# Issue order of the expert gathers: down and up rows of a step alternately in fours

## The chip, the cores and the metric

The kernel runs on one core of one Trainium2 chip. The metric is device microseconds (us) of one execution; the time of the kernel before is the median of three runs.

## What is computed

One inference step of a decoder layer for a prompt of 512 tokens and 8 samples: two sequence mixers (an S5 and a Mamba-2 branch) and, after them, a channel mixer named PEER that retrieves experts. Only PEER touches the change. In float32 throughout, and cut to what matters:

```
for a block of 128 tokens xb (128 x 1024):
    s = scores of 8 heads x 2 halves x 128 keys
    16 best of each half, then the 16 best of their 256 sums  ->  eidx (128, 8, 16), fv
    g = softmax(fv)
    u = expert_down[eidx]                       # one row of 1024 per token, head and place
    act = gelu(sum_d u * xb) * g
    v = expert_up[eidx]                         # the same places of the other table
    out = sum over heads and places of act * v
```

Four such blocks of prompt tokens and one of the samples: 512 + 8 tokens x 8 heads x 16 places, each with one row of 4 KB from each of the two tables (16384 x 1024).

## The kernel before, in words

The last stage, `stage_peer` (L1728 on), holds the whole channel mixer, and beside it the other half of the prompt's front work ("late" work: projections, convolution, the state-space scan, the output projection), cut into beats that each engine takes from a generator (`next(late, None)`) at fixed places between its expert work.

The expert work is cut into **units** (one head of one block of 128 tokens: 32 of them, and one of the samples) and **steps** (half a unit: 8 of its 16 places; the samples are one step). There are 65 steps. For each step:

- VectorE finds the unit's indices ahead of time (`topk`, L2666; its last instruction, L2705, raises `s_top`).
- GpSimd issues eight indirect DMAs of **down rows** (`gather_down`, L2014, L2031): 128 rows of 4 KB, 512 KB each, into slots of a ring of 10, of 12 from step 36 on. Before every second one it waits until VectorE is done with the slots (`s_uused`); at the first step of a unit it also waits for `s_top`.
- VectorE makes eight dot products of them (`products`, L2707, L2715), waiting for each landing. After the first step of a unit comes `topk` of the next unit, after the second nothing of the kind.
- ScalarE takes the gelu, VectorE the weight, TensorE turns four steps' weights (`turned`) and ScalarE spreads them into the stationary matrix Z (`spread`).
- GpSimd issues eight indirect DMAs of **up rows** (`gather_up`, L2034, L2054), four steps behind the down rows (`LAG`), into 8 slots. Before the first and the fifth it waits until TensorE has added up the same half of the step before (`s_vused`); every fourth step also for the turned indices (`s_idxT`).
- TensorE adds up four of them at a time (`add`, L2360, matmuls L2376; L2384 for the samples), waiting for the landings of the four. Its order in step n is: two beats of late work, `add(n - 4, 0)`, two beats, `add(n - 4, 1)`.

All 1,040 gathers go through one DMA queue of GpSimd, in the order of issue; SyncE's queue moves the weights of the late work beside them until about 1340 us. After the last up rows of a block VectorE closes it (`close`, L2732: L2735 and L2737), which reads the sums in PSUM; the first `add` of the blocks that begin at prompt steps 32 and 48 waits for the close of the block before (`s_blkrd`). The up rows are placed by a table: `at_step[n]` is `[n - 4]`, but the up rows of step 0 come at step 1, and at the last step (64) come the up rows of the last five steps.

Of the kernel before, what the change touches and what calls it, by code (L numbers as in the profile page):

```python
# [1722 lines left out]
GATE = 8  # L1723
LAG = 4
VR = 8


def stage_peer(nc, mem, sem, ps, A, O, mod_d, keep_d, scale_d, integers):  # L1728
# [77 lines left out]
    S = 2 * NU  # L1806
# [7 lines left out]
    MORE = 2 * PH * 2 + 4  # L1814
# [13 lines left out]
    at_step = {n: [n - LAG] for n in range(LAG, NSTEP)}  # L1828
# [39 lines left out]
    for tile in in_turn:  # L1868
        name, i, j = tile
# [33 lines left out]
    def last_of(name, i):  # L1903

        return made[name, i, tiles_of.get(name, 2) - 1]
# [5 lines left out]
    def V_at(n, j):  # L1911

        r, b = V_rows[n][j]
        return last_twelve[b] if r else rows[b]
# [7 lines left out]
    with nc.Block() as block:  # L1922
# [81 lines left out]
        @block.gpsimd  # L2004
        def _(pool):
            G = nc.gpsimd
            link = Link(pool, s_pc)
            link(G.memset(Z, 0.0))  # L2008
            link(G.memset(sel, 0.0))
            link(G.affine_select(out=sel, in_=sel, compare_op=ALU.not_equal, fill=1.0, base=0,  # L2010
                                 pattern=[[0, 2 * PH], [-1, NS]], channel_multiplier=1))
            G.iota(iotai, pattern=[[1, TOPK]], base=0, channel_multiplier=0).then_inc(s_const, 1)

            def gather_down(n):  # L2014

                g = steps[n]
                u = unit_at[g]
                if g == S or g % 2 == 0:
                    pool.wait_ge(s_top, u + 1)
                    pool.sem_inc(s_gatep, 1)  # L2020
                if n == MORE:
                    pool.wait_ge(t_mm, last_of("Q", PH - 1))
                    pool.sem_inc(s_gatep, 1)
                for j in range(GATE):
                    i = GATE * n + j
                    if j % 2 == 0 and U_free[i + 1] is not None:
                        pool.wait_ge(s_uused, U_free[i + 1] + 1)
                        pool.sem_inc(s_gatep, 1)
                    k = (g % 2) * GATE + j
                    at = idxS[:, j:j + 1] if g == S else idx[u % 2][:, k:k + 1]  # L2030
                    G.indirect_dma_start(U[i], None, down, bass.IndirectOffsetOnAxis(ap=at, axis=0))\  # L2031
                        .then_inc(s_U[U_sem[i][0]], 16)

            def gather_up(n):  # L2034

                g = steps[n]
                if g != S and g % 4 == 0:
                    pool.wait_ge(s_idxT, g // 4 + 1)
                    pool.sem_inc(s_gatep, 1)
                for j in range(VR):  # L2040
                    r, b = V_rows[n][j]
                    if r and V_before[n, j] is None:
                        if j % 2 == 0:
                            pool.wait_ge(s_uused, GATE * NSTEP - 12 + b + 2)
                            pool.sem_inc(s_gatep, 1)
                    elif j % 4 == 0 and V_before[n, j] is not None:
                        m, k = V_before[n, j]
                        pool.wait_ge(s_vused, 2 * m + 1 + k // 4)
                        pool.sem_inc(s_gatep, 1)
                    if g == S:  # L2050
                        at = idxS[:, j:j + 1]
                    else:
                        at = idxT[(g // 4) % 2][:, VR * (g % 4) + j:VR * (g % 4) + j + 1]
                    G.indirect_dma_start(V_at(n, j), None, up, bass.IndirectOffsetOnAxis(ap=at, axis=0))\  # L2054
                        .then_inc(s_V[r][b], 16)

            for n in range(NSTEP):
                gather_down(n)
                for m in at_step.get(n, ()):
                    gather_up(m)  # L2060

        @block.scalar
        def _(act):
# [945 lines left out]
```

## Time and profile before

| what | us |
|---|---|
| median of three runs | 2028.26 (2025.93 to 2031.54) |
| profiled execution, its own time | 2033.01 |
| its span, first to last instruction | 2031.2 |
| GpSimd busy | 1059.3 (1,104 instructions) |
| VectorE busy | 1377.2 |
| TensorE busy | 1236.7 |

The span is that of the profiled execution; the sums below are made against its own time. A row of a timeline gives start, duration, engine, line, operation, tiles and, in brackets, how long the engine was idle before and what ended that. L2031 is a down gather, L2054 an up gather. The duration of a gather on GpSimd (POOL) is that of its issue alone; when its data are there stands in the rows "DMA to landing".

### The profile page before, as it was taken

How to read it: one execution, taken by the hardware profiler on the slowest of the kernel's cores; microseconds unless marked ns; L12 is line 12 of the kernel's file. 1: busy time of each engine (PE TensorE's matmuls, PEld its weight loads, DVE VectorE, ACT ScalarE, POOL GpSimd, SP SyncE). 2: the span in 40 equal slices, each digit the busy share in tenths (PEclk: the TensorE clock that was granted, in tenths of full speed). 3: DMA queues.
4: the chain of work that ended last, by engine and by line, in shares of the span. 5: the costliest groups of instructions: out<-in, count | busy, mean ns of one | idle time of the engine just before them, and what ended most of it. 6: DMA issues, size and time to landing. Idle time of an engine off the chain costs nothing.

```text
span 2031.2 us, 20955 instructions
## 1 busy us (share of the span) xinstructions
PE 1236.7 (61%) x6679; PEld 733.5 (36%) x6679; DVE 1377.2 (68%) x3357; ACT 432.3 (21%) x924; POOL 1059.3 (52%) x1104
## 2 busy tenths in 40 slices
PE   5999998598678777666376758822325323222344
PEld 3766666466556445444153325500001000000000
DVE  3999932666778655678866675667777776777631
ACT  4113443512333212233100112201101110110000
POOL 1022210001636655666655665667776777777773
PEclk9999999799788888787698869965666556566557
DMA  9366663556989999999999999999999999999996
GB/s 300 118 207 199 209 229 86 199 187 216 398 313 385 402 396 396 404 402 400 409 397 398 381 405 391 393 401 410 394 409 364 408 409 410 410 409 409 399 409 248
DMA packets 260312, 696.11 MB, mean 343 GB/s; under 512 B 23727, under 2 KB 109831, under 8 KB 259103
## 3 DMA queue, kind: packets, MB, share of 16 engines
q0 software_dynamic: 149760, 545.33, 68.2%
q1 hardware_dynamic: 109330, 148.91, 21.9%
q8 instruction: 54, 0.88, 0.2%
q10 hardware_dynamic: 1112, 0.53, 0.1%
q14 instruction: 56, 0.46, 0.1%
HBM read 685.74 MB, written 9.08 MB: 342 GB/s over the span
## 4 chain that ended last, share of the span: by engine, by line
DMA 29%; POOL 15%; PE 11%; DVE 10%; issue 9%; ACT 1%; DVEq 1%; POOLq 0%; ACTq 0%
DMA arena<-in_expert_up_dram,rows 21%; POOL arena L2054 8%; DMA arena<-in_expert_down_dram,expert 8%; POOL arena L2031 7%; PE ps L2376 6%; DVE arena L2715 5%; PE ps L2408 3%; PE ps L2384 1%; DVE arena L2762 1%; PE ps L2587 1%; DMA arena<-in_expert_up_dram,sample 1%; PE ps L1502 0%; DVEq L2656 0%; DVE arena L2663 0%; DVE arena L2662 0%
## 5 line engine op out<-in xcount | busy, mean ns | idle before, releaser
L2715 DVE CUSTOM_DVE_ANT_0 arena<-arena,ps 128x1024 f32<-128x1024 f32 x512 | 612.2, 1219 | 282.2 <-DMA arena<-in_expert_down_dram,expert 271.7
L2376 PE MATMUL ps<-arena 128*32 128x512 f32 x2048 | 369.6, 857 | 619.3 <-DMA arena<-in_expert_up_dram,rows 619.3
L2054 POOL DMA_INDIRECT arena<-in_expert_up_dram,rows x512 | 490.6, 958 | 304.5 <-issue 142.5
L2031 POOL DMA_INDIRECT arena<-in_expert_down_dram,expert x512 | 492.1, 961 | 209.8 <-issue 144.7
L2376 PEld LDWEIGHTS ps<-arena 128*32 128x32 f32 x2048 | 75.3, 137 | 844.7 <-issue 843.0
L2408 PE MATMUL ps<-arena 128*128 128x264 f32 (+1 forms) x1344 | 331.7, 407 | 32.1 <-ACT arena L2113 20.2
L2408 PEld LDWEIGHTS ps<-arena 128*128 128x128 f32 x1344 | 268.1, 203 | 104.0 <-issue 22.5
L736 PE MATMUL ps<-arena 128*128 128x256 f32 (+1 forms) x640 | 156.4, 401 | 0.8 <-ACT arena L541 0.8
L736 PEld LDWEIGHTS ps<-arena 128*128 128x128 f32 x640 | 123.4, 197 | 35.8 <-issue 13.6
L2074 ACT ACTIVATE arena<-arena 128x8 f32<-128x8 f32 x65 | 13.5, 208 | 576.7 <-DVE arena L2715 576.5
L470 POOL TENSOR_TENSOR arena<-arena 128x512 f32<-128x512 f32 x16 | 20.6, 1287 | 181.2 <-DVE arena L1111 181.2
L2008 POOL MEMSET arena<- 128x1024 f32 x1 | 1.0, 956 | 107.8 <-POOLq L2978 107.8
L2074 ACT ACT_TABLE_LOAD x43 | 55.2, 1283 | 0.8
L2587 PE MATMUL ps<-arena 128*128 128x256 f32 (+1 forms) x192 | 44.7, 390 | 0.0
L2084 ACT ACTIVATE arena<-ps 32x32 f32<-32x32 f32 x64 | 13.8, 216 | 144.9 <-PE ps L2356 138.1
L2715 DVE DVE_READ_ACCUMULATOR2_ANT arena<- 128x1 f32 x520 | 43.0, 83 | 0.0
L2069 ACT ACT_TABLE_LOAD x32 | 41.1, 1283 | 1.4 <-PEq L2978 0.9
L2069 ACT ACTIVATE arena<-arena 128x16 f32<-128x16 f32 x33 | 10.1, 307 | 146.2 <-DVE arena L2683 146.2
L2735 DVE TENSOR_TENSOR arena<-ps,arena 128x1024 f32<-128x1024 f32 (+1 forms) x4 | 4.9, 1219 | 53.6 <-PE ps L2376 53.1
L2663 DVE MAX8 arena<-arena 128x8 f32<-128x128 f32 (+1 forms) x99 | 33.6, 339 | 7.3
L2587 PEld LDWEIGHTS ps<-arena 128*128 128x128 f32 (+1 forms) x192 | 29.8, 159 | 17.8 <-issue 8.4
L1354 PE MATMUL ps<-arena 128*128 128x256 f32 x128 | 30.4, 403 | 7.5 <-DVE arena L1436 7.5
(472 smaller groups left out, 1764.8 us busy)
## 6 DMA issues: line engine op xcount, KB each, us to landing
arena<-in_w_in_dram SPq DMA_DIRECT2D x42, 1024.0 KB, 17.4
arena<-in_w_ada_dram SPq DMA_DIRECT2D x32, 512.0 KB, 5.9
arena<-in_w_query_dram SPq DMA_DIRECT2D x16, 1024.0 KB, 17.0
arena<-in_w_ada_dram SPq DMA_DIRECT2D x8, 1024.0 KB, 18.0
arena<-in_w_ada_final_dram SPq DMA_DIRECT2D x16, 512.0 KB, 4.9
arena<-in_expert_down_dram,expert POOLq DMA_INDIRECT x512, 12.5
arena<-in_expert_up_dram,rows POOLq DMA_INDIRECT x512, 12.3
out_dram<-arena SPq DMA_DIRECT2D x13, 512.0 KB, 3.3
```

The lines of the kernel that those rows point to most:

```text
L470: G.tensor_tensor(sr, part[0], part[1], ALU.subtract).then_inc(s_sr, 1)
L736: last = mm(ps[:, 5 + n % 2, 0:wd], w, hA[:, k, 0:wd], start=(k == 0), stop=(k == KD - 1))
L1354: last = mm(ps[:, 4 + m % 4, 0:HA], brw[:, k, m * P:(m + 1) * P], cv[:, k, 0:HA], start=(k == 0), stop=(k == KD - 1))
L2031: G.indirect_dma_start(U[i], None, down, bass.IndirectOffsetOnAxis(ap=at, axis=0))\
L2054: G.indirect_dma_start(V_at(n, j), None, up, bass.IndirectOffsetOnAxis(ap=at, axis=0))\
L2069: SE.activation(w[par], fv, ACT.Exp, bias=ssum[:, 1:2], accum_out=ssum[:, 0:1]).then_inc(s_exp, 1)
L2074: SE.activation(gel[n % 2], dots[n % 2], ACT.Gelu).then_inc(s_gelu, 1)
L2376: last = mm(ps[32 * j:32 * j + 32, c, :], Z[:, j, m, :], V_at(n, 4 * half + j)[:, c * 512:(c + 1) * 512], start=(p % 4 == 0 and m == 0), s ...
L2408: last = mm(ps[:, bank[name, i, j], 0:n], weights(name, i)[:, k, j * P:(j + 1) * P], moving[:, k, 0:n], start=(k == 0), stop=(k == (3 if f ...
L2587: last = mm(ps[0:n, 2 + i, 0:256], mg[:, k, part], weights("wo", j)[:, k, :], start=(k == 0), stop=(k == KD - 1))
L2663: done(V.max(vals[:, 8:16], rep))
L2715: V.tensor_tensor_reduce(U[i], U[i], row, 1.0, 0.0, ALU.mult, ALU.add, dots[n % 2][:, j:j + 1]).then_inc(s_uused, 1)
```

## The change

GpSimd's two functions take the range of rows that they issue, and the loop over the steps calls them with 0 to 3 and then 4 to 7. In a step with the up rows of one step the order is now four down, four up, four down, four up, where it was eight down, eight up. The last step keeps its eight down rows ahead of the forty up rows; steps without up rows keep theirs. The waits at the head of each function stay with its first row.

```
-            def gather_down(n):
+            def gather_down(n, js):
...
-                if g == S or g % 2 == 0:
+                if (g == S or g % 2 == 0) and js[0] == 0:
                     pool.wait_ge(s_top, u + 1)
...
-                if n == MORE:
+                if n == MORE and js[0] == 0:
...
-                for j in range(GATE):
+                for j in js:
...
-            def gather_up(n):
+            def gather_up(n, js):
...
-                if g != S and g % 4 == 0:
+                if g != S and g % 4 == 0 and js[0] == 0:
                     pool.wait_ge(s_idxT, g // 4 + 1)
...
-                for j in range(VR):
+                for j in js:
...
+            fours = (range(0, 4), range(4, 8))
             for n in range(NSTEP):
-                gather_down(n)
-                for m in at_step.get(n, ()):
-                    gather_up(m)
+                ups = at_step.get(n, ())
+                for js in fours:
+                    gather_down(n, js)
+                    if len(ups) == 1:
+                        gather_up(ups[0], js)
+                if len(ups) > 1:
+                    for m in ups:
+                        gather_up(m, range(VR))
```

## Rows read from the trace of the kernel before

**Rows 1.** The page, part 2: busy tenths of the DMA engines in 40 slices.

```profile
DMA  9366663556989999999999999999999999999996
```

**Rows 2.** Stretches: engines' busy time (instructions), PEclk, DMA share, GB/s.

```profile
560.00:580.00 20.00, 13.52 (x48) 11.12 (x48) 18.85 (x48) 7.80 (x18) 6.47 (x7) 0.74 0.91 311
...
590.00:610.00 20.00, 18.64 (x107) 13.11 (x105) 13.34 (x44) 7.22 (x19) 6.13 (x7) 1.00 0.79 270
...
660.00:1310.00 650.00, 449.53 (x2402) 276.66 (x2405) 442.74 (x1068) 140.74 (x272) 404.69 (x424) 0.83 1.03 398
...
1550.00:1580.00 30.00, 22.48 (x71) 4.46 (x69) 22.82 (x61) 6.50 (x13) 16.38 (x17) 0.73 0.90 329
1580.00:2000.00 420.00, 134.54 (x760) 30.73 (x760) 270.53 (x637) 37.44 (x80) 311.30 (x328) 0.62 1.03 408
```

**Rows 3.** Timeline from 1838 to 1885 us, VectorE and GpSimd: one unit.

```profile
1850.85 1.22 DVE L2715 CUSTOM_DVE_ANT_0 arena<-arena,ps 128x1024 f32<-128x1024 f32 x1 [10.30 <-DMA arena<-in_expert_down_dram,expert]
...
1859.79 1.22 DVE L2715 CUSTOM_DVE_ANT_0 arena<-arena,ps 128x1024 f32<-128x1024 f32 x1
...
1871.50 0.17 DVE L2705 CAST expert<-arena 128x16 uint32<-128x16 f32 x1
...
1879.84 0.94 POOL L2031 DMA_INDIRECT arena<-in_expert_down_dram,expert  x1 [0.30 <-issue]
```

**Rows 4.** GpSimd's waits, 660 to 1310 us: total, times, longest.

```profile
POOL arena L2054 <- PE ps L2376: 116.1, 35, 6.9
```

**Rows 5.** Gathers by line in four stretches: issue durations (ns), and issue to landing.

```profile
L2031 POOL DMA_INDIRECT arena<-in_expert_down_dram,expert x1: 932/932/932, 601.4 to 601.4; - x1
...
DMA to landing us min/median/max: 4.4/4.4/4.4
...
L2054 POOL DMA_INDIRECT arena<-in_expert_up_dram,rows x213: 932/937/2920, 659.2 to 1305.7; - x107
...
DMA to landing us min/median/max: 8.3/13.7/19.5
...
L2054 POOL DMA_INDIRECT arena<-in_expert_up_dram,rows x6: 932/936/1319, 1559.3 to 1567.4; - x6
...
DMA to landing us min/median/max: 4.8/5.7/6.0
...
L2054 POOL DMA_INDIRECT arena<-in_expert_up_dram,rows x8: 933/937/940, 1848.9 to 1857.6; - x8
...
DMA to landing us min/median/max: 12.1/12.2/12.3
```

**Rows 6.** Timeline around 1201 us: end of a top-k, first gather that needs it.

```profile
1200.71 0.17 DVE L2705 CAST expert<-arena 128x16 uint32<-128x16 f32 x1
...
1202.23 0.93 POOL L2031 DMA_INDIRECT arena<-in_expert_down_dram,expert  x1 [0.30 <-DVE arena L2715]
```

**Rows 7.** Timelines of GpSimd and TensorE from 588 to 602 us.

```profile
588.25 0.94 POOL L2031 DMA_INDIRECT arena<-in_expert_down_dram,expert  x1 [0.30 <-issue]
601.41 0.93 POOL L2031 DMA_INDIRECT arena<-in_expert_down_dram,expert  x1 [12.22 <-DVE arena L2715]
...
597.76 1.92 PE L2376 MATMUL ps<-arena 128*32 128x512 f32 x16
```

**Rows 8.** Timelines of TensorE and GpSimd from 1548 to 1567 us: the samples.

```profile
1548.74 16.21 PE L2384 MATMUL ps<-arena 128*8 128x512 f32 x31 [12.31 <-DMA arena<-in_expert_up_dram,sample]
...
1559.32 0.93 POOL L2054 DMA_INDIRECT arena<-in_expert_up_dram,rows  x1 [6.83 <-PE ps L2384]
...
1566.18 0.94 POOL L2054 DMA_INDIRECT arena<-in_expert_up_dram,rows  x1 [2.21 <-PE ps L2384]
```

**Rows 9.** Timeline from 1374 to 1384 us: last product, close, next add.

```profile
1374.90 1.22 DVE L2715 CUSTOM_DVE_ANT_0 arena<-arena,ps 128x1024 f32<-128x1024 f32 x1
...
1376.05 1.22 DVE L2735 TENSOR_TENSOR arena<-ps,arena 128x1024 f32<-128x1024 f32 x1
...
1380.13 3.63 PE L2376 MATMUL ps<-arena 128*32 128x512 f32 x16 [13.31 <-DMA arena<-in_expert_up_dram,rows]
```

## The prediction, made before the changed kernel was run

> **What bounds the kernel now.** First the slices of the page: the DMA engines are busy nine tenths or more of nearly every slice from the fourteenth on, that is from about 660 us to the end [rows 1]. The change works only there and in the 160 us before. Next a table of stretches [rows 2]. A DMA share of 1.03 is what this trace shows for engines without a pause (packets overlap a little), and 660 to 1310 and 1580 to 2000 us stand at it. Two early stretches and one about the samples don't. Their lost time, by share: 560 to 580 us, (1.03 - 0.91) / 1.03 x 20 = 2.3; 590 to 610, 4.7; 1550 to 1580, (1.03 - 0.90) / 1.03 x 30 = 3.8. Together 10.8 us. Then one unit in the late part [rows 3]: eight products start from 1850.85 to 1859.79 us, one each 8.94 / 7 = 1.28 us, at the pace at which their rows land, and VectorE had waited 10.3 us for the first. GpSimd issues a gather each 0.94 + 0.30 = 1.24 us [rows 3], a little faster than 1.28. So rows pile up in the queue: issue to landing takes 12.2 us there, against 4.4 us for a gather that meets an empty queue [rows 5]. I call the difference, 7.8 us, the lead. What GpSimd loses in waits is paid only when the lead is used up.
>
> Last, GpSimd's own waits: from 660 to 1310 us it stood 116.1 us in 35 waits for TensorE before an up row [rows 4]. That looks like the place for a gain, but the shortest issue to landing of an up row there is 8.3 us [rows 5]: 3.9 us of lead were left after the worst of them. These waits cost nothing now.
>
> **The change part by part.** No instruction is added or removed: 1,040 gathers and the same semaphore waits. The order changes in 60 of 65 steps (step 1 and 5 to 63).
>
> *Waits for up slots.* An up half reuses the slots of the same half one step before; twelve other gathers lie between, before and after, so the time that TensorE has is 12 x 1.28 = 15.4 us either way. What changes is the spacing: the halves of a step now land 8 gathers apart and not 4, so that the two beats of late work between the two adds fit between the landings. Most of the 116.1 us should go. They are covered by the lead: 0 us.
>
> *Waits for down slots.* With 10 slots the least distance from a product's rows to the gather that takes their slot is 16 gathers, before and after; with 12 slots it grows from 18 to 22. 0 us.
>
> *Products and top-k.* The second four of an eight land four gathers later, 5.1 us, and with them end the products and, on the first step of a unit, the top-k that follows. Now the top-k ends at 1871.67 and the gather that needs it is issued at 1879.84: 8.2 us to spare [rows 3], 3.1 after. The tightest unit in the busy part has 1202.23 - 0.30 - 1200.88 = 1.1 us [rows 6]; it becomes a wait of about 4 us, as long as the least lead seen there, 3.9. 0 us.
>
> *The early gap.* At step 5 GpSimd issues six down rows, the sixth at 588.25, then stands 12.2 us until a product frees slots [rows 7]. Behind it wait four up rows. After the change these come ahead of the fifth down row, but they need TensorE's first add, which starts at 597.76 and takes 1.92 [rows 7]: they go at 600.0 and not earlier. So the queue gets two rows less before the gap (2.6 us of transfer) and resumes 601.41 - 600.0 = 1.4 us sooner: 1.2 us lost. Bounds: the whole 4.7 us gained, if the add comes early enough; 2.6 lost, if the restart is no sooner. I take +1, from the rows.
>
> *The samples.* Their add is slow: 31 of the 32 matmuls take 16.21 us without a pause, 8.4 a half [rows 8]. Now both halves have landed before the first is through; the next up half waits until 1559.32, the other until 1566.18, with gathers landing 4.8 to 6.0 us after issue [rows 5, 8]: no lead, and the engines run dry. After the change the second half lands 10.2 us behind the first, so either half is through about 8.4 us after its own landing, of 15.4, and 15.4 - 8.4 = 7.0 is more than 5.7, the median issue to landing there. The gap closes. It is worth at least the second wait, 2.21 - 0.30 = 1.9 us, at most 3.8 by share. I take -3.
>
> *The close of a block.* The first add of the block at prompt step 32, and at 48, waits for VectorE's close, which follows eight products. Now the products come first anyway: last product at 1374.90, close 1376.05, add 1380.13, when its rows have landed [rows 9]. After the change the four up rows land before the last four down rows, so the add waits: four landings 5.1, the last product 1.2, the close 1.3, the add 3.6, together 11.2 us after the landing of its rows. The next half must be issued 13 x 1.28 - 4.4 = 12.2 us after it, or 10.9 with the 5.7 of [rows 5]. So the lead is eaten up there, and 0 to 0.6 us are lost at each of two places. I take +0.5 for both, nearer to the 5.7, since the next row also goes into a queue that isn't empty.
>
> *The end.* The last step's 48 gathers keep their order. 0 us.
>
> Sum: +1 - 3 + 0.5 = -1.5 us on the profiled execution's own 2033.0, so 2031.5. That execution is 4.7 us above the median of the three runs, 2028.26, to which the same sum gives 2026.8.
>
> *A rule against the rows.* In the late part a gather of 128 x 4 KB lands each 1.28 us, 410 GB/s, and the whole stretch moves 408 [rows 2, 3]. The Trainium skill, DMA: Bandwidth & Descriptors, section Where 436 GB/s comes from, puts the ceiling at 435 GB/s for the ports into SBUF. At that rate a gather would take 1.20 us, an estimate from this page, less than GpSimd's 1.24, and GpSimd's waits would be the bound, which is the third rival below; the trace does not agree, by the landings 1.28 us apart.
>
> **The rivals.**
>
> *Faster, the early gap goes too.* If the first add of step 0 comes early enough, four up rows fill the gap at 590 to 610 us. For it: they are ready to be issued but for that add. Against: TensorE comes to it at 597.76 after late matmuls that the order of gathers does not touch [rows 7]. Then -3 - 4.7 + 0.5 = -7.2: 2021.1 us.
>
> *Slower, the close becomes a hole.* The sum at the close has 0.7 us to spare or 0.6 too little. If VectorE comes to these products late, each microsecond is paid in full, at both places, and by the first rows of a queue with no lead. It decides from the point where the last product ends more than about 1 us after its landing. One half late (5.1 us) costs about 4.4 at each place: -1.5 + 8.8 = +7.3, 2035.6 us. For it: after the change VectorE waits inside a step for the second four and has about 5 us less idle time ahead of the next unit. Against: it has 10.3 us of it in the unit shown [rows 3].
>
> *GpSimd is the bound.* Then the waits of [rows 4] are on the path and would go: 116.1 less 35 x 0.30 of plain issue is 105.6, so about 1923 us. Against: issue to landing of 12.2 where an empty queue gives 4.4 [rows 5], and a steady share of 1.03 [rows 2]. The sums above would all be wrong.
>
> That the change does nothing at all can be left out, as its order is followed literally by one in-order queue.
>
> **How the numbers follow.** A difference of 0.3%, 6.1 us, is about what a measurement of this kernel can tell from no change. The forecast (-1.5, by its bounds -5 to +4) has 0.63 and lies within that. The early gap has 0.2 and GpSimd as the bound 0.02, both faster; the hole at the close 0.11. The last 0.04 is for what I don't see, half of it each way. So faster 0.24, same 0.63, slower 0.13. The likeliest case alone gives 2023 to 2032; the range goes to 2018, where all 10.8 us lost now would be gone, and to 2036, the hole, and leaves out GpSimd as the bound.
>
> **What would show it.** Right: GpSimd's waits for TensorE before up rows shrink to a small part of 116.1 us between 660 and 1310, with the share still 1.03 and the end hardly moved; the stretch 1550 to 1580 comes to a share of 1.0 or more; top-k ends about 3 us before its gather in the late part; the first up gathers go at about 600.0 us; the add at prompt step 32 begins behind the close, and gathers behind it land in about 4 to 6 us. Wrong: shares under 1.0 in new stretches past 660 us, above all behind the two closes; landings at another pace than 1.28 us; or a gap at 590 to 610 us that is filled.

## The result, and the profile after

The changed kernel takes 2031.49 us (median of 20 runs, 2027.07 to 2036.28) against 2027.86 us for the kernel before in the same rounds (20 runs): a ratio of 1.002, 95% interval 1.0011 to 1.0028. The ratio compares all the runs; it is not the quotient of the two medians, which differ by 3.6 us, and the text goes by the ratio. That is about 4.1 us slower (2.2 to 5.7), inside the 0.3% and inside the range given, but a measured loss where a gain of 1.5 us was forecast. The profiled execution spans 2034.4 us. Part 2 of the page of the changed kernel, to be read beside [rows 1]:

```profile
DMA  9366664466989999999999999999999999999996
```

The seventh to ninth digits have moved, none behind them. At this resolution the late part looks as full as before. The stretches of [rows 2], and four new ones, say more (columns as there):

```profile
560.00:580.00 20.00, 13.63 (x48) 11.17 (x48) 18.79 (x47) 7.80 (x18) 6.17 (x7) 0.74 0.86 298
590.00:610.00 20.00, 19.05 (x109) 13.43 (x107) 13.01 (x42) 6.89 (x17) 6.93 (x8) 1.00 0.68 230
660.00:1310.00 650.00, 451.17 (x2383) 281.19 (x2383) 443.50 (x1069) 137.20 (x266) 400.86 (x419) 0.83 1.02 396
1240.00:1260.00 20.00, 12.21 (x57) 8.82 (x57) 13.61 (x47) 4.05 (x12) 6.22 (x7) 0.74 0.89 335
1290.00:1320.00 30.00, 21.47 (x162) 15.19 (x165) 20.06 (x58) 6.83 (x18) 17.32 (x19) 0.89 0.90 340
1380.00:1410.00 30.00, 9.69 (x48) 2.12 (x48) 27.83 (x68) 6.02 (x10) 17.12 (x19) 0.61 1.00 382
1550.00:1580.00 30.00, 18.85 (x63) 3.96 (x65) 19.07 (x41) 3.71 (x9) 19.45 (x21) 0.84 1.01 393
1580.00:2000.00 420.00, 150.69 (x760) 33.29 (x756) 276.96 (x666) 40.43 (x84) 309.54 (x326) 0.56 1.02 404
1735.00:1765.00 30.00, 10.04 (x48) 2.22 (x48) 25.56 (x67) 5.81 (x9) 16.77 (x19) 0.56 0.90 343
```

The samples' stretch (1550 to 1580) has come from a share of 0.90 to 1.01, as forecast. But 1240 to 1260 and 1290 to 1320 us stand at 0.89 and 0.90, and 1735 to 1765 us, behind the second of the two closes, at 0.90; behind the first (1380 to 1410) it is 1.00. Shares under 1.0 in new stretches past 660 us were named in the prediction as a sign of its being wrong. In the kernel before the four were full, or nearly so:

```profile
1240.00:1260.00 20.00, 16.21 (x86) 11.74 (x84) 10.45 (x18) 5.20 (x14) 14.02 (x15) 1.00 1.04 397
1290.00:1320.00 30.00, 25.84 (x188) 16.98 (x184) 17.07 (x35) 5.25 (x16) 20.22 (x22) 0.89 1.00 388
1380.00:1410.00 30.00, 12.27 (x60) 2.68 (x64) 20.49 (x53) 4.45 (x7) 20.99 (x22) 0.56 1.03 410
1735.00:1765.00 30.00, 8.90 (x48) 1.85 (x48) 23.25 (x62) 6.02 (x10) 22.98 (x23) 0.61 1.03 410
```

GpSimd's waits from 660 to 1310 us, the answer to [rows 4]:

```profile
POOL arena L2054 <- PE ps L2382: 116.3, 31, 12.2
```

116.3 us where 116.1 were: the waits have not shrunk at all, and the longest has grown from 6.9 to 12.2 us. Why the sum stays can be worked out. In these 650 us the kernel before issues 423 gathers, the changed one 419 [rows 2, and above; the first of the 424 there begins ahead of 660 us]; at 1.24 us each that is 524.5 and 519.6 us. The other 125.5 and 130.4 us GpSimd has to stand somewhere, because the DMA engines take no more. The waits for slots are back pressure: the new order moved them and did not remove them.

**The measure used below.** The first gather is issued between 488.5 and 498.0 us in the profiles, ahead of everything that the edits touch. So the kernels are compared by the time from the first gather's issue to the last one's landing, cut at the landings of six gathers (where a landing isn't in the trace, the nearest, at 1.28 us a gather). Step n from 5 on begins at gather 48 + 16 (n - 5). Times in us, from one profile of each kernel:

```
                     to 18  -310   -534   -690   -800   -850   -1039   sum
before                32.9  477.3  344.9  204.3  147.0   66.1   244.4  1516.9
changed               36.4  477.6  347.7  205.4  143.7   66.9   245.4  1523.0
step_1_only           36.8  477.6  344.5  204.2  145.5   67.0   244.5  1520.2
step_1_six_two        32.8  478.3  344.5  204.3  146.1   67.1   244.4  1517.5
from_step_5           32.5  478.6  347.6  204.8  143.7   68.3   244.7  1520.2
front_only            32.6  478.1  347.4  203.0  145.9   66.2   244.5  1517.7
front_keep            32.8  476.3  346.2  204.0  147.2   66.1   244.4  1516.9
early_keep            36.4  477.0  346.0  204.3  143.7   67.2   244.8  1519.4
closes_only           33.4  476.8  345.4  204.1  145.9   66.8   244.6  1517.1
closes_pairs          33.2  477.0  345.1  204.6  146.9   65.6   245.3  1517.8
late_only             33.5  476.6  344.9  204.4  143.8   65.8   245.7  1514.6
samples_only          32.8  477.4  344.7  204.1  144.8   66.1   244.4  1514.2
mended_but_closes     33.1  476.9  346.1  204.3  143.9   68.0   244.7  1517.1
mended                32.9  477.0  346.5  203.9  143.7   67.1   244.4  1515.5
```

Columns without an edit scatter by 1 to 2 us. Against that stand four differences: the first column where step 1 is alternated in fours (36.4 to 36.8 against 32.5 to 33.5), the third where steps 21 to 34 are (347.4 to 347.7 against 344.5 to 345.4), the fifth where the samples are (143.7 to 144.8 against 145.5 to 147.2), and less clearly the closes (fourth and sixth).

### The profile page after: what moved, and what is told of

It is laid out like the page before. It is cut to its first block, busy times and chain, and to the rows that moved or that the text cites. A ratio compares the mean times of both kernels' runs of the same rounds, so it can differ in the third digit from the quotient of the medians.

```text
span 2034.4 us, 20955 instructions
## 1 busy us (share of the span) xinstructions
PE 1263.7 (62%) x6679; PEld 740.6 (36%) x6679; DVE 1374.7 (68%) x3357; ACT 431.2 (21%) x924; POOL 1056.4 (52%) x1104
## 4 chain that ended last, share of the span: by engine, by line
DMA 24%; POOL 18%; issue 11%; PE 11%; DVE 10%; DVEq 1%; ACT 1%; POOLq 0%; SPq 0%; ACTq 0%
DMA arena<-in_expert_up_dram,rows 12%; POOL arena L2054 11%; DMA arena<-in_expert_down_dram,expert 9%; POOL arena L2031 7%; PE ps L2414 5%; DVE arena L2721 4%; PE ps L2382 4%; DMA arena<-in_w_in_dram 1%; DMA arena<-in_w_branch_b_dram 1%; DVEq L2662 1%; DVE arena L2768 1%; DMA arena<-in_expert_up_dram,sample 1%; PE ps L1502 1%; DVE arena L2669 1%; PE ps L2390 0%
## 5 line engine op out<-in xcount | busy, mean ns | idle before, releaser
L2382 PE MATMUL ps<-arena 128*32 128x512 f32 x2048 | 389.6, 900 | 549.9 <-DMA arena<-in_expert_up_dram,rows 521.6
L2054 POOL DMA_INDIRECT arena<-in_expert_up_dram,rows x512 | 489.6, 956 | 330.8 <-PE ps L2382 162.3
L2031 POOL DMA_INDIRECT arena<-in_expert_down_dram,expert x512 | 489.7, 956 | 192.5 <-issue 143.7
L2414 PE MATMUL ps<-arena 128*128 128x264 f32 (+1 forms) x1344 | 336.0, 410 | 49.2 <-ACT arena L2119 21.3
L2414 PEld LDWEIGHTS ps<-arena 128*128 128x128 f32 x1344 | 270.3, 205 | 119.5 <-ACT arena L2119 22.7
L736 PEld LDWEIGHTS ps<-arena 128*128 128x128 f32 x640 | 120.9, 193 | 34.9 <-issue 13.6
L1502 PE MATMUL ps<-arena 128*128 128x128 f32 x128 | 23.5, 340 | 38.2 <-ACT arena L2310 20.1
L2075 ACT ACTIVATE arena<-arena 128x16 f32<-128x16 f32 x33 | 10.1, 307 | 162.9 <-DVE arena L2689 162.9
L2741 DVE TENSOR_TENSOR arena<-ps,arena 128x1024 f32<-128x1024 f32 (+1 forms) x4 | 4.9, 1218 | 53.2 <-PE ps L2382 53.2
L1502 PEld LDWEIGHTS ps<-arena 128*128 128x128 f32 x128 | 20.0, 238 | 46.6 <-ACT arena L2310 23.4
```

The source lines that it names most:

```text
L736: last = mm(ps[:, 5 + n % 2, 0:wd], w, hA[:, k, 0:wd], start=(k == 0), stop=(k == KD - 1))
L1502: last = nc.tensor.matmul(ps[:, 4, (2 * b + t % 2) * P:(2 * b + t % 2 + 1) * P], self.qT[t % 2][:, b * P:(b + 1) * P], self.kT[:, t, :], s ...
L2075: SE.activation(w[par], fv, ACT.Exp, bias=ssum[:, 1:2], accum_out=ssum[:, 0:1]).then_inc(s_exp, 1)
L2382: last = mm(ps[32 * j:32 * j + 32, c, :], Z[:, j, m, :], V_at(n, 4 * half + j)[:, c * 512:(c + 1) * 512], start=(p % 4 == 0 and m == 0), s ...
L2414: last = mm(ps[:, bank[name, i, j], 0:n], weights(name, i)[:, k, j * P:(j + 1) * P], moving[:, k, 0:n], start=(k == 0), stop=(k == (3 if f ...
```

## The experiments

In all of them the loop asks, for each step, whether to alternate it:

```
+                mixed = len(ups) == 1 and (CONDITION)
-                for js in fours:
+                for js in fours if mixed else (range(GATE),):
                     gather_down(n, js)
-                    if len(ups) == 1:
+                    if mixed:
                         gather_up(ups[0], js)
-                if len(ups) > 1:
+                if not mixed:
                     for m in ups:
                         gather_up(m, range(VR))
```

Each ratio is to the kernel before in the same rounds (35 runs of it, 12 of the experiment).

### Where the change costs: step 1

GpSimd at step 1 of the changed kernel (timeline):

```profile
515.30 0.94 POOL L2054 DMA_INDIRECT arena<-in_expert_up_dram,rows  x1 [4.77 <-DVE rows L2925]
```

The up rows of step 0 need the transposed indices (`s_idxT`), which VectorE has ready only after the products of step 0. Before, eight down rows of step 1 covered that; now four do, and GpSimd stands 4.77 us, with only the rows of twelve gathers issued so far. Condition: `n == 1`, so that nothing else of the change is left.

> Alternation in step 1 alone, every other step as before. Theory A (the change loses time at single places, and gains at one): in step 1 the up rows now come after four down rows, so GpSimd stands about 4.8 us for the turned indices (s_idxT) while the queue is still short; the gathers of the next steps land about 3 us later in terms of the first gather, and that stays to the end: +3 us (2 to 4) against the kernel before. Theory B (alternation costs a little in every step, in proportion to the 60 steps that it touches, 3.6 us in all): +0.1 us.

Measured: 2029.91 us, ratio 1.0013 (1.0003 to 1.0023), first column 36.8. The complement, `n >= 5`:

> The change without step 1: alternation in steps 5 to 63. Theory A: the loss of step 1 is gone, so 3 us under the changed kernel, +0.6 us against the kernel before (-0.5 to +2). Theory B: 59/60 of the loss stays, +3.5 us.

Measured: 2029.4 us, 1.0013 (1.0001 to 1.0024), where the expectation was nearly none: first column back at 32.5, but the third at 347.6. So the loss has two sources of like size, one at step 1 and one behind step 5.

What in step 1 costs, the wait for the indices or the later second half? The dose decides: step 1 as six down, four up, two down, four up, all else in the old order.

```
+                if n == 1:
+                    gather_down(n, range(0, 6))
+                    gather_up(ups[0], range(0, 4))
+                    gather_down(n, range(6, 8))
+                    gather_up(ups[0], range(4, 8))
+                    continue
```

> Alternates step 1 alone, but as six down, four up, two down, four up (step 1 in fours measured +3.3 us from first gather's issue to last landing). Theory 1 (what step 1 costs is GpSimd's wait for VectorE's transposed indices with an empty queue, 4.8 us behind four down rows): two more down rows cover 2.5 us of it, the wait is about 2.3 us and the cost +0.5 to +1.5 us. Theory 2 (the cost is the later landing of the second four down rows, which VectorE's products and top-k wait for): with six rows first, only two are late, by the same 5.1 us, and the cost stays at +3.

Measured: 2027.21 us, 1.0007 (0.9995 to 1.0019), first column 32.8: nothing lost, less still than the first theory's +0.5 to +1.5. Of each of the two kernels the first up row (timeline) and, from the view of line L2054 there, issue to landing of the rows at that place. In fours alone:

```profile
513.17 0.94 POOL L2054 DMA_INDIRECT arena<-in_expert_up_dram,rows  x1 [4.77 <-DVE rows L2926]
```

```profile
DMA to landing us min/median/max: 4.5/5.4/5.7
```

As six and two:

```profile
511.60 0.94 POOL L2054 DMA_INDIRECT arena<-in_expert_up_dram,rows  x1 [2.28 <-DVE rows L2926]
```

```profile
DMA to landing us min/median/max: 7.3/7.3/7.6
```

The wait shrinks by the two issues put ahead of it, 2 x 1.24 = 2.48 us. After the long wait a row lands 4.5 us after issue, as in an empty queue (4.4 in [rows 5]): the engines had run dry. After the short one it is 7.3, and the rest of the wait was covered.

### Where the change costs: steps 31 and 33

ScalarE, TensorE and GpSimd of the changed kernel around 1250 us (timeline):

```profile
1246.59 0.31 ACT L2075 ACTIVATE arena<-arena 128x16 f32<-128x16 f32 x1 [5.15 <-DVE arena L2689]
...
1246.89 0.37 ACT L2310 ACTIVATE arena<-ps 128x264 f32<-128x264 f32 x1
...
1247.31 2.08 PE L1502 MATMUL ps<-arena 128*128 128x128 f32 x8 [9.67 <-ACT arena L2310]
1249.18 4.64 PE L2414 MATMUL ps<-arena 128*128 128x264 f32 x16
1253.75 1.92 PE L2382 MATMUL ps<-arena 128*32 128x512 f32 x16
...
1256.52 0.94 POOL L2054 DMA_INDIRECT arena<-in_expert_up_dram,rows  x1 [12.18 <-PE ps L2382]
```

Read from the top: ScalarE stands 5.15 us in the softmax (L2075), because VectorE's top-k (L2689) now comes after a second four that land later. Behind the softmax in ScalarE's order is the copy L2310 of the late work, which itself needs nothing of the experts. TensorE waits 9.67 us for it, does its late matmuls, and only then the add that frees GpSimd's slots. TensorE's waits from 1235 to 1320 us, before and after:

```profile
PE ps L1502 <- ACT arena L2304: 2.9, 6, 0.5
```

```profile
PE ps L1502 <- ACT arena L2310: 18.5, 6, 9.7
```

The test has two arms. One alternates steps 6 to 35 alone; the other takes the copy out from behind the softmax in the two units concerned:

```
+                early = 2 if u in (15, 16) else 0
+                for _ in range(early):
+                    next(late, None)
                 if 0 < i < len(units) - 1:
                     softmax(i + 2, (i + 1) % 2)
...
-                for _ in range(4):
+                for _ in range(4 - early):
                     next(late, None)
```

> Alternates steps 6 to 35 only. Theory 1 (in steps 31 to 33 the later top-k holds ScalarE's softmax, behind which in its order stands the copy that TensorE's late matmuls wait for, and behind those the adds): holes in the DMA share at about 1250 and 1300 us, +3 us in the time from first gather's issue to last landing against before, and no change at 1550 to 1580 us (share stays near 0.90). Theory 2 (that hole depends on the state that step 1 or 5 left): 0 +- 1 us.

Measured: 2028.02 us, 1.0011 (0.9998 to 1.0023). The same edit of ScalarE on top of the whole change:

> The changed kernel, and ScalarE makes two of its four late copies in units 15 and 16 ahead of the softmax and not behind it. Theory 1 (the holes at 1250 and 1300 us come from those copies standing behind a softmax that waits for the later top-k): TensorE's waits for ScalarE's copy there (9.7 and 6.9 us) fall under 2 us, the holes go, and the time from first gather's issue to last landing is 1520 (after 1523.0). Theory 2 (the add there is late for another reason, such as the four up rows of the second half landing 8 gathers apart): the waits move to another releaser and the measure stays at 1523 +- 1.

Measured: 2031.0 us, 1.0026 (1.0014 to 1.0038); in its profile 1519.4 from first issue to last landing, shares of 1.04 and 1.03 where the holes were, and 2.8 us as the longest of TensorE's waits for the copy. The time did not follow the profile, so the pair was made anew without step 1 and the rest:

> Alternates steps 6 to 35 only, with the two late copies of units 15 and 16 ahead of the softmax. Pair to the run that alternates 6 to 35 without it. Theory 1 (the order on ScalarE is the cause of the hole at steps 31 to 33): the 34 gathers from the 500th to the 534th, 54.5 us without it and 52.4 in the kernel before, take 52.4 +- 0.7; time the same as before within 0.1%. Theory 2 (early_keep's profile was only a lucky run): 54.5 again.

Measured: 2027.04 us, 1.0001 (0.9986 to 1.0016); the 34 gathers took 52.9 us. Stretches and TensorE's waits for the copy, steps 6 to 35 alternated without the edit of ScalarE:

```profile
1240.00:1260.00 20.00, 15.06 (x74) 11.41 (x75) 13.87 (x38) 3.40 (x12) 6.10 (x8) 0.80 0.89 322
1290.00:1320.00 30.00, 20.54 (x168) 14.21 (x168) 19.90 (x53) 5.70 (x17) 17.43 (x19) 0.89 0.90 343
```

```profile
PE ps L1502 <- ACT arena L2311: 18.6, 6, 9.7
```

With it:

```profile
1240.00:1260.00 20.00, 14.60 (x70) 9.62 (x68) 11.40 (x25) 3.47 (x9) 11.12 (x12) 0.91 1.04 394
1290.00:1320.00 30.00, 15.09 (x136) 9.03 (x128) 16.68 (x36) 4.45 (x11) 18.72 (x20) 0.76 1.03 398
```

```profile
PE ps L1502 <- ACT arena L2311: 4.1, 5, 1.5
```

Both holes and the waits come and go with ScalarE's order, with or without the rest of the change. Their price is less sharp: the third column rises by 2.7 us (347.4 to 347.7 against a mean of 344.9), and the edit takes back half of it (346.0 to 346.5 in four kernels), 1.4 us by the means, too little for the intervals of the times, which are 2 to 3 us either way. Where the other 1.3 us of that column go stays open. The 34 gathers give a higher share, 1.9 of 2.7 us: from the 500th to the 534th the seven kernels in the old order take 51.9 to 53.2 us, the three without the edit 54.5 to 55.6, the four with it 52.9 to 53.2.

### Little at the closes

Products, close, add and next up row at step 36 of the changed kernel, which adds the up rows of prompt step 32 (step 53 does it for prompt step 48); a timeline, the answer to [rows 9]:

```profile
1382.34 1.22 DVE L2721 CUSTOM_DVE_ANT_0 arena<-arena,ps 128x1024 f32<-128x1024 f32 x1
...
1383.62 1.22 DVE L2721 CUSTOM_DVE_ANT_0 arena<-arena,ps 128x1024 f32<-128x1024 f32 x1
...
1384.76 1.22 DVE L2741 TENSOR_TENSOR arena<-ps,arena 128x1024 f32<-128x1024 f32 x1
...
1386.08 6.04 PE L2382 MATMUL ps<-arena 128*32 128x512 f32 x32 [13.96 <-DVE arena L2741]
...
1390.55 0.93 POOL L2054 DMA_INDIRECT arena<-in_expert_up_dram,rows  x1 [7.69 <-PE ps L2382]
```

The add does begin behind the close, and GpSimd stands 7.69 us; up rows behind it land 5.4 to 6.0 us after issue, so the lead was just used up. At step 53 the picture is the same (8.05 us). Condition `n in (36, 53)`:

> Alternation in the two steps alone (36 and 53) whose first add waits for VectorE's close. Theory A: GpSimd waits about 8 us there for TensorE before the fifth to eighth gather behind it, the lead is used up, the DMA share falls under 0.95 in some 15 us behind each, 1 to 2 us lost at each: +2.5 us (1.5 to 4). Theory B: 2/60 of 3.6 us, +0.1 us.

Measured: 2026.18 us, 0.9992 (0.998 to 1.0003): a miss. With the next step in the old order sixteen other gathers lie between the half that is added late and the one that takes its slots, not twelve, so this kernel did not test what it was made for. `n in (36, 37, 53, 54)` does:

> Alternates steps 36, 37, 53 and 54 only, so that between the late add of each block close and the up half that needs its slots there lie 12 gathers, as in the changed kernel (36 and 53 alone left 16 between them, and cost nothing: 2026.18 against 2025.91). Measured as the time from the first gather's issue to the last gather's landing: before 1516.9, after 1523.0. Theory 1 (the close stands behind the second four products, and the engines run dry twice): +3.8 us against before in that measure (1.6 at step 36, 2.2 at step 53), GpSimd waits 7 to 8 us for TensorE's add behind each close, and gathers behind it land within 6.5 us of issue. Theory 2 (the lead covers the closes and the losses there come from what the alternated steps ahead of them have used up): 0 +- 1 us.

Measured: 2026.26 us, 1.0003 (0.9991 to 1.0014), fourth and sixth columns 204.6 and 65.6: the first theory's 3.8 us falls. GpSimd's row behind the first close:

```profile
1377.91 0.93 POOL L2054 DMA_INDIRECT arena<-in_expert_up_dram,rows  x1 [2.45 <-PE ps L2383]
```

It stands 2.45 us only, yet the row lands after the same 5.4 us. Over all fourteen kernels the column to gather 690 is 204.3 to 205.4 where steps 36 and 37 are alternated (mean 204.7 of five) and 203.0 to 204.4 elsewhere (204.0 of nine), the one to 850 is 65.6 to 68.3 where 53 and 54 are (67.2) and 65.8 to 67.1 elsewhere (66.5). That is 0.7 us each, within the scatter. The cut at 850 falls too early for the second close, though. From gather 816, where step 53 begins, to gather 900 the five kernels take 111.2 to 111.8 us and the nine others 110.4 to 110.6, so this close costs 0.9 us, clear of the scatter. For the first, 534 to 590 gives 74.6 to 75.4 against 72.8 to 73.8, 1.4 us, of which half is made up by gather 690. By its share of 0.90 the stretch behind the second close would have lost (1.03 - 0.90) / 1.03 x 30 = 3.8 us; the landings are 0.9 us later, and why the share falls further than that is not shown.

### Where it gains: the samples

TensorE and GpSimd of the changed kernel (timeline), the answer to [rows 8]:

```profile
1548.24 8.58 PE L2390 MATMUL ps<-arena 128*8 128x512 f32 x16 [7.66 <-DMA arena<-in_expert_up_dram,sample]
1558.48 6.60 PE L2390 MATMUL ps<-arena 128*8 128x512 f32 x15 [1.66 <-DMA arena<-in_expert_up_dram,sample]
...
1557.63 0.94 POOL L2054 DMA_INDIRECT arena<-in_expert_up_dram,rows  x1 [4.75 <-PE ps L2390]
```

The add comes in two pieces with a pause, since the second half lands later, GpSimd waits once for 4.75 us where it waited 6.83 and 2.21, and the share is 1.01. The condition `n >= 37 and n != 53` keeps this and leaves the costly places out:

> Alternation in steps 37 to 63 but not in 53: none of the places where I see a loss, and the place where I see a gain (the samples, steps 44 and 45). Theory A: -2 us (-1 to -3), no stretch past 1310 us with a share under 1.0. Theory B: 26/60 of 3.6 us, +1.6 us.

Measured: 2025.93 us, 0.9989 (0.9978 to 0.9999), a gain that the medians alone do not show (2025.91 for the kernel before). And `44 <= n <= 45`, the samples alone:

> Alternates the samples' step and the next only. Theory 1 (the samples' gap alone gives back the gain): the share at 1550 to 1580 us is 1.0 or more (0.90 before), the 14 gathers from the 690th to the 704th take 17.8 us and not 20.4, and the time is 2 to 3 us less than before, ratio 0.9987. Theory 2 (the gap closes only when the steps ahead are alternated too): share near 0.90, no gain.

Measured: 2022.85 us, 0.9986 (0.9974 to 0.9998), its fifth column 144.8 against 145.5 to 147.2 in the old order and 143.7 to 143.9 where all steps about it are alternated. The 14 gathers from the 690th to the 704th take 17.8 us (20.4 before), as the first theory said. From the 690th to the 720th the seven kernels that alternate these two steps, this one among them, take 39.1 to 39.3 us, the seven others 40.8 to 41.6: two steps of sixty carry this gain of 2.1 us.

### All at once

The whole change, but step 1 as six and two, steps 36, 37, 53 and 54 in the old order, and the edit of ScalarE:

> The changed kernel with the places that cost taken out: step 1 as six down, four up, two down, four up; steps 36, 37, 53, 54 in the old order; two late copies ahead of the softmax in units 15 and 16. Theory 1 (these are the places where the changed kernel lost): from first gather's issue to last landing 1514.5 +- 1 (before 1516.9, after 1523.0), time 0.9987 of before. Theory 2 (there is a loss spread over the alternated steps that no place shows): at or above before, 1.000 or more.

> As the mended kernel, but with the four steps of the closes alternated. Theory 1 (each close costs about what its section showed, 1.2 and 0.5 us): 1516 +- 1 in the same measure, 1.5 to 2 us above the mended kernel. Theory 2 (each close becomes a hole of 4.4 us): 1523. Theory 3 (nothing is lost at the closes): as the mended kernel within 0.7 us.

Measured: 2023.71 us, 0.9985 (0.9972 to 0.9998), and with the closes alternated 2025.11 us, 0.9988 (0.9975 to 1.0001); 1515.5 and 1517.1 us from first issue to last landing. The times do not tell the two apart; the 1.6 us between the profiles agrees with what the closes cost by place (0.7 and 0.9). The mended kernel's stretches (columns as above):

```profile
1240.00:1260.00 20.00, 14.72 (x76) 10.82 (x75) 11.78 (x24) 3.84 (x10) 12.83 (x14) 0.97 1.04 396
1290.00:1320.00 30.00, 15.32 (x127) 8.70 (x125) 16.79 (x32) 3.10 (x9) 20.89 (x23) 0.72 1.03 399
1380.00:1410.00 30.00, 9.48 (x52) 2.03 (x44) 17.96 (x34) 1.70 (x3) 18.48 (x20) 0.56 0.94 358
1550.00:1580.00 30.00, 13.61 (x64) 2.84 (x62) 23.14 (x63) 6.67 (x13) 22.94 (x23) 0.72 1.01 393
```

The holes at 1250 and 1300 us are gone; behind the first close a share of 0.94 is left, which its fourth column does not show (203.9). Of the other alternated steps only those in the third column still cost something (346.5 against 344.9): most of the loss sat at places, not in the pattern. It is faster than both kernels, but no better than alternating the samples alone.

## Why the prediction was wrong

By columns, the change costs 3.6 us at step 1 (mean 36.5 of three against 32.9), 2.7 at steps 21 to 34, 0.7 and 0.9 at the closes, and gains 2.6 at the samples (mean 143.8 of six against 146.4): +5.3 in all, where one pair of profiles gives 6.1 and the times 4.1 (2.2 to 5.7).

- **A term that was missing, put at nothing without a reason.** Step 1 is counted among the 60 steps whose order changes, but only the waits for up slots, down slots and top-k were costed, not the wait for the turned indices at the head of that step's up rows. It is the largest loss: GpSimd stands 4.77 us, which costs 3.6. The trace of before had no such wait to show, since eight down rows covered it; the rule to go through every wait that a moved instruction stands behind would have found it.
- **Products and top-k, "0 us": the step that failed.** In the late part the top-k ends 3.7 us before its gather (1879.87 and 1883.55 us), where 8.2 less 5.1 = 3.1 was worked out. The wait of about 4 us at the tightest unit did not come: its gather is issued at 1205.38 us, 2.6 us after the top-k. So it was right that the lateness costs the down gathers themselves nothing. But the top-k has a second reader, ScalarE's softmax, and in ScalarE's order late work stands behind it that TensorE waits for. The chain was followed to GpSimd, not through ScalarE: 2.7 us, of which ScalarE's order is shown to make about half; the rest is open.
- **Waits for up slots, "most of the 116.1 us should go": wrong, at no cost.** 116.3 us are left. Room for the late work between the adds does not decide their sum. That they cost nothing was right: they are what the DMA engines' pace leaves over.
- **The early gap: mechanism right, its cost not found.** Its first up rows were put at 600.0 us and go at 600.93 (timelines of GpSimd and TensorE):

```profile
600.93 0.94 POOL L2054 DMA_INDIRECT arena<-in_expert_up_dram,rows  x1 [13.94 <-PE ps L2382]
...
598.17 1.92 PE L2382 MATMUL ps<-arena 128*32 128x512 f32 x16
```

  The gap stays, and the shares about it have fallen (0.91 to 0.86, 0.79 to 0.68), but the column that holds it shows no cost: 477.4 in the mean of the five kernels that alternate step 5, 477.3 in the nine others, where 1 us was taken.
- **The samples: right.** -3 taken, -2.6 found by the column, -2.1 by the gathers from the 690th to the 720th. The stretch shows 1.01, and the samples alone give a ratio of 0.9986.
- **The close: mechanism right, size too small.** +0.5 was taken for both together and 1.2 was the bound; 1.6 is found. The rival that made it 4.4 us at each place did not come by the landings, though the share behind the second close did fall to 0.90: at step 36 the last product began 1.28 us behind the one before it (1382.34, 1383.62), at the pace of the landings, with no lateness of VectorE on top.
- **GpSimd as the bound: out.** The pace of the late part is still set by the DMA engines, 404 GB/s at a share of 1.02 in the stretch above. The Trainium skill, DMA: Bandwidth & Descriptors, section Where 436 GB/s comes from, puts the ceiling of the ports into SBUF at 435 GB/s; the trace does not come to it: a landing each 1.28 us is 410 GB/s [rows 3], and none of the stretches shown has more.

The sum, -1.5, missed by 5.6 us against the times. With the two failed steps at their measured size (+3.6 and +2.7) it would have been +4.8. The bounds of the parts, -4.7 to +2.6 for the early gap, -3.8 to -1.9 for the samples and 0 to +1.2 for the closes, add up to -8.5 to +1.9; the -5 to +4 of the prediction is not their sum, and a loss of 4.1 us had no place in the parts. That the time still lies in the range given is luck: the upper end of the range came from the hole at the closes, and the loss came from elsewhere.

## What to carry to other kernels

When an in-order queue is reordered, list every wait that each moved instruction stands behind, those that were hidden before too, and follow every result that comes later to all its readers: the second reader here was an in-order engine with unrelated work behind the wait. Waits of an engine that feeds a saturated queue are back pressure: here a new order left their sum where it was. Look instead for the few places where the queue runs dry, and change the order there alone.

## What was not expected of the hardware

The lead, as worked out from issue to landing, overstates what is left in the queue while other transfers run beside the gathers. In the changed kernel the last gather issued ahead of the 12.18 us wait went out at 1243.40 us and landed at 1263.84, 20.4 us later. By the measure of the prediction that is a lead of 16.0 us, more than the wait. Yet the DMA engines had next to nothing to do already at the end of the wait (stretches, columns as above):

```profile
1254.00:1256.00 2.00, 2.00 (x18) 0.62 (x11) 1.05 (x2) 0.46 (x2) 0.00 (x0) 1.00 0.64 254
1256.00:1258.00 2.00, 2.00 (x11) 1.71 (x10) 0.00 (x0) 0.00 (x0) 1.18 (x2) 1.00 0.20 80
```

A share of 0.20 is some 3 of 16 engines at work (0.20 x 16 = 3.2), while the gathers ahead still landed about one each 1.25 us. VectorE's products of the last four of them confirm it, since each starts when its rows are there (timeline):

```profile
1260.03 1.22 DVE L2721 CUSTOM_DVE_ANT_0 arena<-arena,ps 128x1024 f32<-128x1024 f32 x1 [4.98 <-DMA arena<-in_expert_down_dram,expert]
...
1263.86 1.22 DVE L2721 CUSTOM_DVE_ANT_0 arena<-arena,ps 128x1024 f32<-128x1024 f32 x1
```

That would fit a few engines that lag behind the others while the late work's weights move beside the gathers; no run here tests it. Where only gathers run, as at 1300 us, the measure holds: issue to landing was 12.55 us, a lead of 8.2, and a wait of 7.49 with one issue of 1.24 was enough to bring the queue down. There too the share is low at the end of the wait (0.31 from 1308 to 1310 us), but the last row issued ahead of it lands 3.8 us after that end, and at 1250 us 7.3 us after.
